# Attention scores as three rounded products, the first weight unit in two pieces, and attention units moved into the neighbouring projections

## The edit

- Scores: the queries are rounded by ScalarE (`q_rounded`, kept in weight buffers that are free at that time), GpSimd subtracts to get the low part (in `ml`), the keys are split once during the output projection before (`k_hi`, `k_l`). A unit's scores become three rounded products in place of one in full float32. The low part of the probabilities (`a_pl`) moves into the third raw weight buffer.
- The scores of units 0 and 1 are issued after products 12 and 20 (of 24) of the last query projection, the first unit's exponentials among that projection's evacuations. The values of units 14 and 15 and the turn of unit 15 are issued after products 2, 10 and 5 of the first gate projection. The wait for the copy of the turned sample probabilities moves from the end of that projection to the first sample values.
- The first weight unit is loaded and split in two pieces, 256 columns first, and the first input tiles are loaded between; for the first projection the low-weight products come before the low-input ones.
- A few semaphores are merged (left out below).

```diff
--- before.py
+++ after.py
@@ -58,6 +58,9 @@
 M_ROOM = 48
 
 
+FIRST = 2 * P
+
+
 U_RG = 0
 U_ORG = U_RG + 2 * NT
 U_XBC = U_ORG + 8
@@ -154,6 +157,8 @@
         with ExitStack() as c:
             ml = sb(c, "ml", [P, NT, T], F32R)
         mix = sb(top, "mix", [P, NT, T])
+        with ExitStack() as c:
+            w_rounded = sb(c, "w_rounded", [P, RAW, UNIT], F32R)
         wraw = sb(top, "wraw", [P, RAW, UNIT])
         with ExitStack() as c:
             w_room = sb(c, "w_room", [P, SLOTS, UNIT])
@@ -261,6 +266,8 @@
 
         with ExitStack() as cx:
             sb(cx, "x_pad0", [P, 8])
+            with ExitStack() as c:
+                k_l = sb(c, "k_l", [P, NT, NM], F32R)
             kT = sb(cx, "kT", [P, NT, NM])
             with ExitStack() as c:
                 v_l = sb(c, "v_l", [P, 2, D], F32R)
@@ -279,9 +286,9 @@
                 o_mh1 = sb(c, "o_mh1", [P, NT, T], F32R)
             with ExitStack() as c:
                 v_h = sb(c, "v_h", [P, 2, D], F32R)
+                k_hi = sb(c, "k_hi", [P, NT, NM], F32R)
+                x_pad = sb(c, "x_pad", [P, NT * T - 8 * D])
                 a_ph = sb(c, "a_ph", [P, NT, Q], F32R)
-                a_pl = sb(c, "a_pl", [P, NT, Q], F32R)
-                x_pad = sb(c, "x_pad", [P, NT * T - 6 * D - 2 * NT * Q])
                 b_q = sb(c, "b_q", [P, NT, NB * (ST + DS)])
                 a_row = sb(c, "a_row", [P, T])
                 a_mx = sb(c, "a_mx", [P, 2, MH])
@@ -298,6 +305,7 @@
             o_res = sb(c, "o_res", [P, NT, T])
         o_mh, o_part = (o_mh0, o_mh1, o_mh2), (o_part0, o_part1)
         a_p = a_row[:, 0:MH * NM].rearrange("p (h m) -> p h m", h=MH)
+        a_pl = w_rounded[:, 2, :].rearrange("p (t i) -> p t i", i=Q)
 
 
         unit_landed = [sem(f"unit_landed{i}") for i in range(RAW)]
...
@@ -445,11 +453,25 @@
 
         def pair(u):
 
-            return slice(2 * (u % 2), 2 * (u % 2) + 2), 3 + u % 2, 7 if u % 2 else 2, u % 2
+            return slice(2 * (u % 2), 2 * (u % 2) + 2), 3 + u % 2, 2 if u % 2 else 7, u % 2
 
         def head_and_tokens(u):
 
             return u % MH, 2 * (u // MH)
+
+        def q_rounded(u):
+
+            h, t = head_and_tokens(u)
+            if t // 2 % 2 == 0:
+                ring, a = w_rounded[:, h // 2, :], 2 * (h % 2)
+            else:
+                ring, a = (whi if h < 2 else wlo)[:, (U_XG + AHEAD) % SLOTS, :], 2 * (h % 2)
+            return ring[:, a * 2 * P:(a + 2) * 2 * P].rearrange("p (d i) -> p d i", d=2)
+
+        def q_rows(a, u):
+
+            h, t = head_and_tokens(u)
+            return a[:, 2 * h:2 * h + 2, t * P:(t + 2) * P]
 
         def gate_bank(c, w):
 
@@ -496,9 +518,12 @@
                         sp.wait_ge(*split_ready(n - RAW))
                     sp.dma_start(wraw[:, n % RAW, :], A["w_stream"][n]).then_inc(unit_landed[n % RAW], 16)
 
-            sp.dma_start(mix[:, 0, :], A["xT"][:, 0, :]).then_inc(x_in[0], 16)
-            load_units(1)
-            for k in range(1, NT):
+            sp.dma_start(wraw[:, 0, 0:FIRST], A["w_stream"][0][:, 0:FIRST]).then_inc(w_first, 16)
+            for k in range(2):
+                sp.dma_start(mix[:, k, :], A["xT"][:, k, :]).then_inc(x_in[k], 16)
+            sp.dma_start(wraw[:, 0, FIRST:UNIT], A["w_stream"][0][:, FIRST:UNIT]).then_inc(unit_landed[0], 16)
+            loaded[0] = 1
+            for k in range(2, NT):
                 sp.dma_start(mix[:, k, :], A["xT"][:, k, :]).then_inc(x_in[k], 16)
             load_units(2)
             sp.dma_start(r_par[:], A["rg_par"]).then_inc(rpar_in, 16)
...
@@ -704,7 +729,11 @@
                     nc.gpsimd.tensor_tensor(z_ss[:, k // 4, :], z_ss[:, k // 4, :], z_sq[:], ALU.add).then_inc(z_ssd, 1)
                 if k:
                     lo_units(U_Z + 3 * k + 2, U_Z + 3 * k + 4)
-            lo_units(U_OSSD + 1, UNITS)
+            lo_units(U_OSSD + 1, U_XG + AHEAD)
+            for u in range(HALVES):
+                pool.wait_ge(q_hi, u + 1)
+                gtt(q_rows(ml, u), q_rows(mix, u), q_rounded(u).bitcast(F32), ALU.subtract).then_inc(q_lo, 1)
+            lo_units(U_XG + AHEAD, UNITS)
             for i, (c0, w) in enumerate(LN_COLS):
                 for ob in range(1, NT):
                     pool.wait_ge(out_added, 6 * NT + NT * i + ob + 1)
@@ -733,19 +762,23 @@
 
                 if j == J_RG:
                     thirds = [(bank[:, c, 0:CW], slice(CW * c, CW * c + CW)) for c in range(3)]
-                    pe.wait_ge(hi_done, 1)
+                    pe.wait_ge(x_hi, 1)
                     for k in range(NT):
                         w = slice(k * P, (k + 1) * P)
-                        pe.wait_ge(x_hi, k + 1)
+                        pe.wait_ge(x_hi, k + 2)
+                        if k == FIRST // P:
+                            pe.wait_ge(hi_done, 1)
                         for out, cols in thirds:
                             mm(out, wh[:, w], xh[:, k, cols], start=k == 0, stop=False)
-                        pe.wait_ge(x_lo, k + 1)
-                        for out, cols in thirds:
-                            mm(out, wh[:, w], xl[:, k, cols], start=False, stop=False)
                         if k == 0:
+                            pe.wait_ge(x_lo, 1)
+                        if k == FIRST // P:
                             pe.wait_ge(*split_ready(0))
                         for out, cols in thirds:
-                            last = mm(out, wl[:, w], xh[:, k, cols], start=False, stop=k == NT - 1)
+                            mm(out, wl[:, w], xh[:, k, cols], start=False, stop=False)
+                        pe.wait_ge(x_lo, k + 2)
+                        for out, cols in thirds:
+                            last = mm(out, wh[:, w], xl[:, k, cols], start=False, stop=k == NT - 1)
                             if k == NT - 1:
                                 last.then_inc(proj_ready, 1)
                     return
@@ -763,7 +796,7 @@
                     pe.wait_ge(*split_ready(n))
                 project(j, whi[:, n % SLOTS, :], wlo[:, n % SLOTS, :], P, bank_free, beside)
 
-            def project_all(j, n, tiles, freed, before, phase, first_free):
+            def project_all(j, n, tiles, freed, before, phase, first_free, beside=lambda k, i: None):
 
 
                 for k in range(tiles):
@@ -774,7 +807,7 @@
                             pe.wait_ge(*first_free(3 * ((j + k) % 2) + c))
                         if k >= 2:
                             pe.wait_ge(freed, before + 3 * (k - 2) + c + 1)
-                    project_unit(j + k, n + k, bank_free)
+                    project_unit(j + k, n + k, bank_free, lambda i: beside(k, i))
 
             def out_project(s, base, wide, first_free, after_step=lambda n: None):
 
...
@@ -1136,7 +1169,6 @@
 
 
 
-            project_all(J_Q, U_Q, NT, proj_evac, 3 * (NT + 1 + XBC), "O1", lambda b: bank_added(1, b))
             def turn(u):
                 heads, _, bk, _ = pair(u)
                 pe.wait_ge(a_n, u + 1)
@@ -1171,13 +1203,16 @@
 
             def scores(u):
                 _, bk, _, _ = pair(u)
-                h, t0 = head_and_tokens(u)
-                pe.wait_ge(*((a_e, u - 1) if u >= 2 else (proj_evac, 3 * (NT + 1 + XBC + NT - 1 + u))))
+                h, _ = head_and_tokens(u)
+                pe.wait_ge(*((a_e, u - 1) if u >= 2 else (proj_evac, 3 * (NT + 1 + XBC + NT - 2) + u + 1)))
+                pe.wait_ge(q_lo, u + 1)
+                qh, ql = q_rounded(u), q_rows(ml, u)
                 for j in range(2):
-                    t = t0 + j
+                    out, tok = bank[:, bk, j * NM:(j + 1) * NM], slice(j * P, (j + 1) * P)
                     for d in range(2):
-                        last = mm(bank[:, bk, j * NM:(j + 1) * NM],
-                                  mix[:, 2 * h + d, t * P:(t + 1) * P], kT[:, 2 * h + d, :], start=(d == 0), stop=(d == 1))
+                        mm(out, qh[:, d, tok], k_hi[:, 2 * h + d, :], start=(d == 0), stop=False)
+                        mm(out, qh[:, d, tok], k_l[:, 2 * h + d, :], start=False, stop=False)
+                        last = mm(out, ql[:, d, tok], k_hi[:, 2 * h + d, :], start=False, stop=(d == 1))
                 last.then_inc(a_s, 1)
 
             def sample_scores(b, d):
@@ -1194,10 +1229,17 @@
                 if d:
                     last.then_inc(b_used, 1)
 
-            scores(0)
-            for u in range(HALVES):
-                if u + 1 < HALVES:
+            def first_scores(k, i):
+
+                if (k, i) in ((NT - 1, 12), (NT - 1, 20)):
+                    scores((i - 12) // 8)
+
+            project_all(J_Q, U_Q, NT, proj_evac, 3 * (NT + 1 + XBC), "O1", lambda b: bank_added(1, b), first_scores)
+            for u in range(HALVES - 1):
+                if u:
                     scores(u + 1)
+                if u == 1:
+                    pe.wait_ge(proj_evac, 3 * (NT + 1 + XBC + NT))
                 if u:
                     attend(u - 1)
                 if u % 4 == 1:
@@ -1209,6 +1251,8 @@
```

(111 more changed lines are left out.)

## The computation

```python
proj = xf @ w_in.astype(f32)
rg_x, rg_gate, ssd_xbc, ssd_z, ssd_dt, xa_q, xa_gate = jnp.split(proj, offs, axis=-1)
...
q = xa_q.reshape(bsz, seqlen, MEM_HEADS, MEM_HEAD_DIM)
s = jnp.einsum('blhd,bmhd->bhlm', q, mem_k.astype(f32)) * (MEM_HEAD_DIM ** -0.5)
pr = jax.nn.softmax(s, axis=-1)
o = jnp.einsum('bhlm,bmhd->blhd', pr, mem_v.astype(f32)).reshape(bsz, seqlen, D_XA)
xa_out = o * jax.nn.silu(xa_gate)
```

## Baseline

| | |
|---|---|
| time, median of 3 runs | 1165.13 us (1165.11 to 1165.71) |
| the profiled execution's own time | 1164.37 us |
| its span in the profile | 1162.3 us |
| TensorE matmul busy | 1141.1 us (98%), granted clock 0.998 |
| VectorE busy | 598.4 us (51%) |
| ScalarE busy | 452.6 us (39%) |
| GpSimd busy | 343.1 us (30%) |
| chain of waits that ended last | TensorE 97%, VectorE 1%, ScalarE 1% |

### Profiler output for the unedited kernel

One profiled execution on the slowest core, in us unless ns is written; L12 is line 12 of the kernel. 1 busy time (PEld: TensorE's weight loads), 2 busy tenths in 40 slices (PEclk: granted clock), 3 DMA queues, 4 the chain that ended last, 5 costly groups with the idle time before them and its releaser, 6 DMA issues.

```text
span 1162.3 us, 17640 instructions
## 1 busy us (share of the span) xinstructions
PE 1141.1 (98%) x7407; PEld 1086.3 (93%) x7407; DVE 598.4 (51%) x789; ACT 452.6 (39%) x732; POOL 343.1 (30%) x215
## 2 busy tenths in 40 slices
PE   7999999999999999999999999999999999999997
PEld 7999999899999999888899989999998899999996
DVE  7666666636137777777722475221003753444257
ACT  5566655542132323666444452111213332222113
POOL 2111221012212211588674561321210002224430
PEclk9999999999999999999999999999999999999999
DMA  7111110045411110222432333734101232235122
GB/s 283 59 41 42 46 47 31 1 131 176 157 72 53 39 37 1 80 93 90 145 123 84 127 109 135 213 90 182 39 17 73 109 146 109 109 145 180 42 94 93
DMA packets 43646, 111.74 MB, mean 96 GB/s; under 512 B 5632, under 2 KB 26000, under 8 KB 41008
## 3 DMA queue, kind: packets, MB, share of 16 engines
q1 hardware_dynamic: 25808, 87.11, 21.0%
q10 hardware_dynamic: 17760, 23.51, 6.5%
HBM read 90.37 MB, written 20.24 MB: 95 GB/s over the span
## 4 chain that ended last, share of the span: by engine, by line
PE 97%; DVE 1%; ACT 1%; DMA 0%; issue 0%; POOL 0%; SPq 0%; ACTq 0%
PE bank L721 26%; PE bank L722 25%; PE bank L723 25%; PE bank L909 3%; PE bank L1179 2%; PE bank L1159 2%; PE bank L1037 2%; PE bank L1046 1%; PE bank L1031 1%; PE bank L969 1%; PE bank L918 1%; PE bank L971 1%; PE bank L874 1%; PE bank L876 1%; PE bank L875 1%; PE bank L1191 1%
## 5 line engine op out<-in xcount | busy, mean ns | idle before, releaser
L618 POOL TENSOR_TENSOR wlo<-wraw,whi 128x1024 fp32r<-128x1024 f32 x84 | 215.0, 2565 | 685.9 <-ACT whi L1263 685.9
L721 PE MATMUL bank<-xh,whi 128*128 128x352 f32 x1224 | 397.9, 325 | 1.7 <-issue 1.1
L722 PE MATMUL bank<-xl,whi 128*128 128x352 f32 x1224 | 392.6, 321 | 0.0
L723 PE MATMUL bank<-xh,wlo 128*128 128x352 f32 x1224 | 392.6, 321 | 0.0
L721 PEld LDWEIGHTS bank<-xh,whi 128*128 128x128 f32 x1224 | 229.7, 188 | 6.1 <-issue 4.3
L722 PEld LDWEIGHTS bank<-xl,whi 128*128 128x128 f32 x1224 | 230.0, 188 | 0.9
L723 PEld LDWEIGHTS bank<-xh,wlo 128*128 128x128 f32 x1224 | 229.7, 188 | 0.0
L721 PE MATMUL bank<-o_mh,whi 128*128 128x352 f32 (+1 forms) x432 | 141.2, 327 | 1.4 <-ACT z_ss L1502 0.7
L722 PE MATMUL bank<-ml,whi 128*128 128x352 f32 (+1 forms) x432 | 139.6, 323 | 0.0
L723 PE MATMUL bank<-o_mh,wlo 128*128 128x352 f32 (+1 forms) x432 | 139.5, 323 | 0.0
L1263 ACT ACTIVATE whi<-wraw 128x1024 fp32r<-128x1024 f32 x87 | 91.8, 1059 | 112.3 <-DVE o_part L1741 62.6
(11 more groups left out here) (312 smaller groups left out, 1788.5 us busy)
## 6 DMA issues: line engine op xcount, KB each, us to landing
wraw<-in_w_stream SPq DMA_DIRECT2D x92, 512.0 KB, 3.5
partial<-o_part ACTq DMA_DIRECT2D x48, 176.0 KB, 2.4
b_kv<-in_cache_k SPq DMA_DIRECT2D x8, 1024.0 KB, 5.6
b_kv<-in_cache_v SPq DMA_DIRECT2D x8, 1024.0 KB, 5.7
mix<-in_xT SPq DMA_DIRECT2D x8, 528.0 KB, 7.6
o_part<-in_xT ACTq DMA_DIRECT2D x24, 176.0 KB, 3.0
o_part<-partial ACTq DMA_DIRECT2D x24, 176.0 KB, 3.1
wraw<-in_h0T SPq DMA_DIRECT2D x8, 512.0 KB, 3.3
```

Of the source, the lines that this page charges most:

```text
L618: nc.gpsimd.tensor_tensor(lo_of(n), wraw[:, n % RAW, :], hi_of(n).bitcast(F32), ALU.subtract).then_inc(lo_done, 1)
L721: mm(out, lh, rh, start=first, stop=False)
L722: mm(out, lh, rl, start=False, stop=False)
L723: return mm(out, ll, rh, start=False, stop=last)
```

## On the chip

The edit saved 0.79% of the run time.

| | before | after |
|---|---|---|
| time, median (5 runs each) | 1165.54 us (1165.11 to 1165.87) | 1156.32 us (1155.89 to 1156.51) |
| ratio | | 0.9921, 95% interval 0.991 to 0.9932 |
| span in the profile | 1162.3 us | 1154.5 us |
| start of the first useful matmul | 7.07 us | 6.43 us |
| start of the second weight unit | 20.37 us | 19.99 us |

The kernel became 9.2 us faster (7.9 to 10.5 by the interval); 7.7 were forecast. The two profiled executions lie 7.8 us apart, since that of before was a little quicker than its median.

What follows compares the result with a forecast made beforehand. TensorE was taken to bound the kernel nearly everywhere. Start 0.9, attention 3.8 and edges 3.0 summed to 7.7 us saved: predicted 1157.5 us, range 1154.5 to 1161.5.

Steps and rivals of the forecast that it cites:

- the two large terms: Attention's scores as rounded matmuls, 3.8 us saved, and first and last attention units beside the projections, 3.0 us saved.
- Cheaper scores: Attention units: scores as twelve rounded matmuls save TensorE 0.30 us per unit, 4.8 us over 16 units, 3.8 counted.
- The 1 us held back for the chain: Attention: VectorE's 3.60 us chain between reduces is hardly shortened, so 1 us of the scores' 4.8 is taken back.
- The edges: First two units under the query projection, last units' values among gate products: waits and ramp removed, together 3.0 us saved.
- The start: First matmul: released by the input tile's rounding, not the whole first weight unit's, about one rounding earlier; 0.9 us saved.
- The feared other side: Attention: GpSimd's subtraction slows VectorE, chain beyond 4.1 us per unit, 16 units lose 8 us, 1169 us; slower 0.03.

## Afterwards

### Why the prediction was right

The forecast was 1157.5 us, 7.7 us faster; the kernel measured 1156.32, 9.2 us faster. The direction, the range and the mechanisms of the two large terms held. The main cause of the gain has two halves of about equal weight, both between the query projection and the attention gate: the cheaper scores, and the overlap of the attention's first and last units with the projections beside it. With the scores put back to one full-precision product the kernel took 1160.52 us (4.2 us back), with the places put back 1160.89 us (4.6 us back). By the traces, without the start of the kernel, the two are worth 3.9 us each when taken from the whole, and 7.4 together. The stretches of the profiled executions, in us, show where each half acts ("turn" is the transposition of a unit's probabilities on TensorE):

| stretch | before | after | full-precision scores again | places put back |
|---|---|---|---|---|
| start to the second weight unit | 20.37 | 19.99 | 19.61 | 20.69 |
| from there to the second unit's turn | 873.46 | 871.74 | 872.35 | 873.72 |
| twelve units, to the fourteenth's turn | 49.18 | 45.82 | 49.18 | 45.81 |
| from there to the third weight unit of the gate | 34.71 | 32.35 | 32.62 | 34.41 |
| the rest | 184.58 | 184.65 | 184.33 | 184.50 |

With full-precision scores the twelve units in the middle take just what they took before, so nothing else in the change touched them.

- Cheaper scores, forecast as 0.30 us per unit of attention and 4.8 us in 16 units, less 1 us for a VectorE chain that is nearly as long, 3.8 in all. A unit went from 3.59 to 3.30 us from turn to turn, and in the kernel with the full-precision scores it was 3.59 again: 0.29 per unit. Reading the full cost of the scores from the starts of the matmuls behind them, and not from recorded durations, was right.
- The 1 us held back for the chain. The reasoning took the 3.60 us from one reduce to the next for the chain's own length, which would hardly shorten. It was TensorE's unit of 3.59 us seen from VectorE: before, VectorE waited 0.53 us in it for TensorE's values, and after it is 3.46 us or less, with TensorE free of waits. That is longer than TensorE's 3.30; every fourth unit, with the samples' scores in it (4.79 us between reduces), gives the slack back, as the forecast had it. Four units went from 16.39 to 15.27 us, 1.12 of the 1.20 that TensorE alone would give. So little was taken back. But the chain had then caught up with TensorE: with a third of the scores' products left out, 5.7 us of TensorE work in the twelve units in the middle, those units took 45.76 us against 45.82. The 1.1 us by which that kernel was faster came from the units at the edges.
- The edges, forecast as 3.0 us. The pieces named there (1.2 for the first probabilities, as much again of the ramp, 0.6 for the samples, as much again at the end) add up to 3.6, so the sum had a slip. The traces show 3.9: with the places put back, the ramp behind the query projection is 2.0 us longer and the way from the fourteenth turn into the gate projection 2.1, while the rest, 184.3 to 184.7 us in the four traces, only scatters. Part of it is that the halves help each other: with cheaper scores and the old places the wait for the first probabilities is 1.6 us and no longer 1.2, because the scores that used to cover it are shorter.
- The start, forecast as 0.9 us from a rounding that ends that much earlier. The first matmul began only 0.64 us earlier (7.07 to 6.43), since the first input tile landed behind the first weight piece and its rounding ran from 5.20 to 6.28. In the two profiled executions the second unit began 0.38 us earlier, because the first matmuls run 0.29 us apart until 10.6 us or so in both, and 0.16 apart after that; the forecast did not reckon with this pace. Over all the traces the gain at the second unit is 0.4 us on average, and 0.7 without the one whose pace changed latest. With the start put back alone the kernel took 1157.25 us, 0.9 us more, but the intervals of that comparison do not tell 0.9 from 0.4. What the start is worth stays open.
- The feared other side, GpSimd's subtraction slowing VectorE, exists on a small scale. Only the scaling of the maxima grew, from 0.17 to 0.25 or 0.36 us, and once, in the third unit, to 1.28; TensorE did not wait for it. From reduce to reduce it is 3.46 us with a subtraction beside the scaling and 3.39 without.

That 7.7 lies so near the 7.8 us of the two profiled executions is partly luck: for these two the start was put 0.5 us too high and the edges, the slip among them, 0.5 to 0.9 too low.

What stays open: of the 1.4 us between the two measures of the gain (9.2 by medians, 7.8 by the two profiled executions) 1.2 are the profiled execution of before, 1164.37 us where the median was 1165.54. Why single executions differ so, the pace at the start apart, was not followed further.

### What to carry to other kernels

A product in full float32 need not be the cheap form where other engines have room to round the operands: three rounded products cost 0.29 us less per unit here. Before taking more work from the bounding engine, measure the next chain, and not between two points that the bounding engine itself sets apart: here the chain had caught up, and the next 5.7 us of TensorE work in the middle units were worth 0.06. A pipeline's ramp can be filled from the stage beside it, which was worth 3.9 us here, and the cheaper the stage becomes the more of its ramp is bare (a wait of 1.6 us in place of 1.2).

### What the hardware showed beyond that

- TensorE's first matmuls of 352 columns started 0.29 us apart, which is the 1.2 GHz level, and later ones 0.16 apart, the 2.4 GHz level. The granted clock of the profile says 1.00 for all of the first 13 us, but the record behind it begins only at 10.49 us (10.52 in the kernel before), where the pace changes: the 1.00 ahead of that is no reading, and the pace has to be taken from the starts. The change of pace came 3.55 to 5.97 us after the first matmul in six traces. With thrown-away matmuls from 0.99 us on the record begins at 4.65 us, and there was no half pace in the useful work at all. The Trainium skill, TensorE: Matmul & The Clock Gate, Part 1, says that "the default state is throttled, and activity releases the throttle"; the trace with the early matmuls agrees.
- In the trace after, VectorE's scaling of two maxima met a subtraction of GpSimd's eleven times, and each time the two ended within 0.03 us of each other. Timeline after:

```profile
908.91 1.30 POOL L735 TENSOR_TENSOR ml<-mix,w_rounded 128x512 fp32r<-128x512 f32 x1 [3.62 <-ACT w_rounded L1645]
...
909.87 0.36 DVE L2158 TENSOR_SCALAR a_mx<-a_mx 128x2 f32<-128x2 f32 x1
...
932.21 0.17 DVE L2158 TENSOR_SCALAR a_mx<-a_mx 128x2 f32<-128x2 f32 x1
```

GpSimd ends at 910.21 and the scaling at 910.23; at 932.21, with no subtraction running, it takes 0.17 us. In the third unit, where three subtractions follow one another, the scaling begins at 889.77, 0.02 us before the first ends, and ends at 891.05 with the second: 1.28 us. The reduces and copies that read PSUM were not longer (0.68 and 0.69 us). The Trainium skill, SBUF — State Buffer, on the two sides of SBUF, states that the port pair which VectorE and GpSimd share is an exclusive lock and that, for a VectorE operation in a 2-port mode or with two SBUF inputs, the later one "fully blocks"; the trace agrees for this operation, which has one SBUF input. That it runs in a 2-port mode no run here shows.
